# Half-array matmuls for the head pairs, every low half of the FFN and gate weights on VectorE, and rewritten last stages in a hybrid decoder block on 8 cores

## The chip, the cores and the metric

The kernel runs on 8 cores of one Trainium2 chip. The time is the device time in microseconds (us) of the slowest core; here the median of three executions. Each core computes its own 128 of the 1,024 tokens, and for the retention and the attention also what it needs of the 1,024 tokens that end with its own. No data moves between cores.

## The reference, cut to what matters

```python
h = rms_norm(x, g_pre_mix);  z = h @ w_in           # q, k, v, gate (8 heads x 64), c_q 256, c_kv 128, k_pe 32
# retention per head: within = (q k^T * causal decay) v ;  cross = q state ;  state += (k * decay)^T v
y_ret = silu(gate) * group_norm(cross + within)
# MLA: low-rank q and kv, rotary part of 32, causal softmax
x = x + rms_norm(concat(y_ret, y_mla) @ w_o, g_post_mix)
u = causal_depthwise_conv(rms_norm(x, g_pre_ffn) @ w_up, width 3)    # 2 x 2816 columns
x = x + rms_norm((gelu(u[:, :2816]) * u[:, 2816:]) @ w_down, g_post_ffn)
e = (p @ w_ple) * sigmoid(x @ w_ple_gate + b_ple_gate)
x = x + rms_norm(e, g_post_ple)
```

All data is float32, d_model 1024, depth 1.

## The kernel before

Five engines run programs written out by hand and meet at counted semaphores; the order of each program is the order of its code. The stages follow each other: keys, values and latents of the 8 tiles of 128 tokens (line 1470, with `add_state` at 1527 after each of six tiles), the queries and gates of the core's own 130 columns (128 tokens and 2 of halo), attention over 8 heads and a ninth pass for the halo, with the retention's small matmuls set between the heads, then w_o, the FFN, and the gate of the per-layer embedding.

Weights arrive in units of 512 KB in a ring of 10 (`unit`, line 559); unit u is asked for once unit u - 10 is used up. In the FFN a block j of 22 is a gate unit and an up unit (`project`, 16 float32 matmuls of 130 columns, line 1549) and, three blocks later, a down unit (`down`, 6 matmuls of 512 columns, line 1838). Down units and the eight units of `w_ple_gate` are the moving operand, and each is split first: ScalarE rounds it to a high half (`part_hi`, line 980), another engine subtracts for the low half (`part_lo`, GpSimd, line 703; five of the gate's on VectorE, line 1364). The block's product f is made by `norm_up` (VectorE, 1359), two taps (ScalarE, 989), four convolution steps (VectorE, 1373), gelu (ScalarE, 996) and `multiply` (VectorE, 1388 to 1391); `down(j)` waits for f_hi, f_ready and part_lo.

After the last down unit: squares of both halves of the output (`f_sq`, ScalarE 1011), gain (VectorE 1403), the reciprocal root (GpSimd 708, 709), `add_x2` (VectorE 1408), transposes (`turn_x2`, TensorE 1867), copies `x2_hi` and `x2_lo` (ScalarE 1019, VectorE 1413), 96 matmuls of 256 columns (`gate`, 1871), sigmoid, product, norm, store. `keep_warm` issues matmuls of ones (1555) to fill a wait.

A head pair's retention takes `score_slots` (TensorE 1630; two tiles of 130 columns for each of two heads, zero-padded so that the contraction is over 128 rows), `mask_sT` (VectorE 1196) and `retain` (TensorE 1640 and 1643). `score(n)` (lines 1695 to 1701) and `turn_probs` (1711) are head n's scores and transposes.

A float32 matmul stands as two records in the profile, one of the rounded type fp32r as one.

## Time and profile before

| | |
|---|---|
| median of 3 runs | 381.2 us (380.23 to 381.98) |
| profiled execution, its own time | 378.05 us |
| its span on the slowest core (7) | 376.5 us |
| spans of the eight cores | 369.8 to 376.5 us |
| TensorE busy | 356.9 us, 95% of the span |
| VectorE, ScalarE, GpSimd busy | 214.0, 157.9, 131.1 us |
| TensorE's share of the chain that ended last | 77% |
| bytes moved by one core's DMA | 69.43 MB, mean 184 GB/s |

The span runs from the first to the last instruction; 1.5 us of the execution lie around it. A busy TensorE says that matmuls are in flight, not that they go at full rate. Every time below is that of core 7 in the profiled execution.

### The profile page before, as it was taken

What the parts mean: (1) busy time and instruction counts of PE and PEld (TensorE: products, weight loads), DVE (VectorE), ACT (ScalarE), POOL (GpSimd) and SP (SyncE); (2) the same over time, 40 slices, a digit from 0 to 9 for tenths busy, and PEclk for the clock granted to TensorE, in tenths of its full rate; (3) what the DMA queues carried; (4) which work ended last, traced back from release to release, by engine and by line L of the source; (5) the groups of instructions that cost most, each with busy time, mean ns of one, the idle gap of its engine ahead of it and who ended that gap; (6) DMA issues with size and microseconds to landing.
All of it is one profiled execution on the core that took longest, in us unless ns stands there. A gap on an engine that the chain in (4) does not pass through costs nothing.

```text
span 376.5 us, 7304 instructions; the slowest of 8 cores (369.8 to 376.5 us)
## 1 busy us (share of the span) xinstructions
PE 356.9 (95%) x2356; PEld 327.8 (87%) x2356; DVE 214.0 (57%) x446; ACT 157.9 (42%) x327; POOL 131.1 (35%) x135
## 2 busy tenths in 40 slices
PE   6989999999999999999999999999999999996981
PEld 5978899999999998788799989899999999995881
DVE  0689873653420457566570363666656766657774
ACT  4466631460310436554641244344444344354623
POOL 2223773541530900222120000555544354356424
PEclk9999999999999999999999989888888989887798
DMA  6995898203000779100000899999889988988001
GB/s 163 312 329 217 246 322 329 111 3 111 2 0 5 234 227 280 55 0 3 1 2 10 242 307 348 295 331 297 298 285 277 285 297 271 297 279 248 0 2 56
DMA packets 19908, 69.43 MB, mean 184 GB/s; under 512 B 2208, under 2 KB 3616, under 8 KB 19744
## 3 DMA queue, kind: packets, MB, share of 16 engines
q1 hardware_dynamic: 19584, 68.36, 57.1%
q10 hardware_dynamic: 288, 0.61, 0.6%
q8 instruction: 20, 0.33, 0.3%
q14 instruction: 16, 0.13, 0.1%
HBM read 68.44 MB, written 0.52 MB: 183 GB/s over the span
## 4 chain that ended last, share of the span: by engine, by line
PE 77%; issue 6%; DVE 6%; ACT 4%; DMA 3%; SPq 1%; POOL 1%; DVEq 0%; ACTq 0%; POOLq 0%
PE banks L1549 24%; PE banks L1470 21%; PE banks L1838 8%; PE banks L1745 4%; DMA x_raw<-in_x_turned 3%; PE banks L1726 3%; PE banks L1701 3%; PE banks L1711 2%; PE banks L1527 1%; PE banks L1555 1%; PE banks L1816 1%; PE banks L1695 1%; PE banks L1871 1%; DVE part L1364 1%; PE banks L1630 1%
## 5 line engine op out<-in xcount | busy, mean ns | idle before, releaser
L1549 PEld LDWEIGHTS banks<-h_own,unit_ring 128*128 128x128 f32 x864 | 110.2, 206 | 1.7
L1549 PE MATMUL banks<-h_own,unit_ring 128*128 128x130 f32 x864 | 110.9, 291 | 0.0
L1470 PE MATMUL banks<-w_kvl,x_part 128*128 128x336 f32 (+1 forms) x504 | 93.3, 343 | 2.9 <-ACT w_kvl L740 2.8
L1470 PEld LDWEIGHTS banks<-w_kvl,x_part 128*128 128x128 f32 x504 | 82.9, 188 | 11.9 <-issue 4.5
L1373 DVE SCALAR_TENSOR_TENSOR conv_acc<-up_normed,gains,conv_acc 128x128 f32<-128x128 f32 x88 | 48.1, 605 | 27.6 <-ACT conv_acc L989 27.6
L1838 PE MATMUL banks<-part,ffn_inner 128*128 128x512 f32 x88 | 31.0, 447 | 4.0 <-DVE ffn_inner L1388 3.3
L703 POOL TENSOR_TENSOR part<-unit_ring,part 128x1024 fp32r<-128x1024 f32 x10 | 23.6, 2358 | 27.1 <-ACT part L980 27.1
L703 POOL TENSOR_TENSOR part<-unit_ring,part_rows 128x1024 fp32r<-128x1024 f32 x10 | 23.7, 2374 | 24.2 <-ACT part_rows L980 24.2
L695 POOL TENSOR_SCALAR probs<-probs,inverse 128x1024 f32<-128x1024 f32 (+1 forms) x9 | 10.1, 1119 | 54.3 <-DVE inverse L1287 54.3
L996 ACT ACTIVATE gelu<-conv_acc 128x128 f32<-128x128 f32 x22 | 6.8, 310 | 45.8 <-DVE conv_acc L1373 45.8
L1838 PEld LDWEIGHTS banks<-part,ffn_inner 128*128 128x128 f32 x88 | 18.2, 216 | 7.5 <-issue 4.8
L1107 DVE SCALAR_TENSOR_TENSOR rope_products<-banks,rstd_x,rope_cos 128x512 f32<-128x512 f32 x8 | 6.0, 750 | 31.7 <-PE banks L1470 31.2
L989 ACT ACTIVATE conv_acc<-up_normed,gains 128x128 f32<-128x128 f32 x44 | 19.2, 484 | 9.8 <-DVE up_normed L1359 9.7
L771 ACT ACTIVATE lat_raw<-banks,rstd_x 128x160 f32<-128x160 f32 x8 | 3.1, 394 | 47.7 <-PE banks L1470 47.7
L1048 DVE SCALAR_TENSOR_TENSOR w_kvl<-w_raw,w_kvl 128x592 fp32r<-128x592 f32 x16 | 14.1, 894 | 14.1 <-ACT w_kvl L740 14.1
L980 ACT ACTIVATE part<-unit_ring 128x1024 fp32r<-128x1024 f32 x18 | 18.8, 1051 | 6.6 <-DMA unit_ring<-in_units 5.2
L703 POOL TENSOR_TENSOR part_rows<-unit_ring,part 128x1024 fp32r<-128x1024 f32 x5 | 12.2, 2446 | 22.4 <-ACT part L980 22.4
L1838 PE MATMUL banks<-part_rows,ffn_inner 128*128 128x512 f32 x44 | 17.9, 448 | 0.0
L634 POOL TENSOR_SCALAR rstd_lat<-sum_lat 128x1 f32<-128x1 f32 x8 | 2.0, 253 | 44.6 <-ACT lat_junk L772 44.5
L1745 PE MATMUL banks<-mix,unit_ring 128*128 128x130 f32 x128 | 15.5, 278 | 0.0
L1745 PEld LDWEIGHTS banks<-mix,unit_ring 128*128 128x128 f32 x128 | 14.8, 192 | 0.2 <-issue 0.2
L1470 PE MATMUL banks<-w_kvl,x_third 128*128 128x336 f32 (+1 forms) x72 | 13.1, 342 | 0.7 <-ACT v_rows L777 0.7
(233 smaller groups left out, 584.6 us busy)
## 6 DMA issues: line engine op xcount, KB each, us to landing
unit_ring<-in_units SPq DMA_DIRECT2D x98, 512.0 KB, 6.2
w_raw<-in_w_kvl SPq DMA_DIRECT2D x7, 596.0 KB, 13.5
x_row<-in_x_rows SPq DMA_DIRECT2D x8, 512.0 KB, 7.4
x_raw<-in_x_turned SPq DMA_DIRECT2D x6, 512.0 KB, 5.8
row_gains<-in_row_gains SPq DMA_DIRECT2D x1, 1536.0 KB, 16.5
mask_raw<-in_masks SPq DMA_DIRECT2D x1, 640.0 KB, 4.4
consts<-in_consts SPq DMA_DIRECT2D x1, 582.0 KB, 11.0
x_own<-in_x_own SPq DMA_DIRECT2D x1, 520.0 KB, 10.6
```

The costliest lines, as they stand in the source:

```text
L695: pool.tensor_scalar(row, row, m.inverse[0:rows, n:n + 1], 1.0, ALU.mult, ALU.mult).then_inc(s.prob_ready, 1)
L703: pool.tensor_tensor(m.parts[1][i % PARTS], m.ring[:, MOVING[i] % RING, :], m.parts[0][i % PARTS].bitcast(F32), ALU.subtract).then_inc(rea ...
L980: act.activation(m.parts[0][i % PARTS], m.ring[:, u % RING, :], ACT.Copy).then_inc(s.part_hi, 1)
L989: act.activation(m.acc[:, j % 2, i, :], m.up[:, j % 2, i, HALO:OWN], ACT.Identity, scale=m.gains[:, C_TAP2 + c:C_TAP2 + c + 1], bias=m.gai ...
L1048: dve.scalar_tensor_tensor(m.w[1][:, k, cols], m.w_raw[:, k, cols], m.w_in[:, k, 0:1], m.w[0][:, k, cols].bitcast(F32), ALU.mult, ALU.subt ...
L1373: return dve.scalar_tensor_tensor(acc, z[:, i, HALO - back:OWN - back], m.gains[:, tap + c:tap + c + 1], acc, ALU.mult, ALU.add)
L1470: last = pe.matmul(out, m.x[xi][t][:, k, :], m.w[wi][:, k, a:b], start=(k == 0 and xi + wi == 0), stop=(k == KD - 1 and (xi, wi) == end))
L1549: last = pe.matmul(out, w[:, k, :], acts[:, k, :], start=(k == 0), stop=(k == KD - 1))
L1701: last = pe.matmul(out, lat[a], m.lat_T[b][:, cols], start=False, stop=(a == 1))
L1726: last = pe.matmul(ps[:, 6, 0:2 * P], m.lat_parts[a][:, t, :], m.prob_T[b][:, t, :, :], start=(t == 0 and a + b == 0), stop=(t == TILES - ...
L1745: return pe.matmul(ps[:, MIX_BANKS[b // 2], (b % 2) * OWN:(b % 2 + 1) * OWN], w[:, k * P:(k + 1) * P], m.mix[:, k, :], start=(k == 0 and b ...
L1838: last = pe.matmul(ps[:, 4 + c, :], m.f[a][:, j % F_SLOTS, :], column_half(m.parts[b][j % PARTS], c), start=(j == 0 and a + b == 0), stop= ...
```

## The change

In words, engine by engine:

- **TensorE.** `add_state`, `score_slots` and the matmuls of the keys' up-projection (`uk`) are split by head: eight matmuls of 64 stationary and 64 moving columns for four of 128 by 128; and, with a contraction over 64 rows, four of 130 columns for two of 260, and eight of 130 for four of 260. `score_slots(pair)` now makes both tiles of a pair. The first is set one head later; `retain` is called for two pairs at a time, after heads 4 and 5. `keep_warm` after the FFN goes from 10 to 4. The bias of the embedding's gate is added for all four quarters by a matmul with the identity.
- **VectorE** makes all 30 low halves. In block j of the FFN it is set between `norm_up(j)` and the convolution. The sum under the root (`add_total`) moves here from GpSimd, behind a low half; the last quarter of the output too.
- **GpSimd** has no low halves any more and keeps the power, three products and earlier work.
- **ScalarE** loads the tables of gelu and sigmoid by a dummy activation ahead of their first use, takes `cq_sq` ahead of two larger copies, and splits the fourth slice of w_kvl ahead of the third part of x. Four `part_hi` of the gate stand together ahead of the third `x2_hi`.
- **SyncE** asks for `row_gains` (1.5 MB in SBUF) not at the FFN's start but 6 units before its end.

```diff
@@ -37,7 +37,7 @@
 
 WARM_UP = 12
 X1_WAIT = 4
-F_WAIT = 10
+F_WAIT = 4
...
-POOL_GATES = (0, 4, 6)
-
-GATE_TAIL = 3
+GATE_TAIL = 2
...
-SCORE_BANKS = (7, 6, 7, 6, 6, 7, 7, 7)
+SCORE_BANKS = (6, 7)
...
@@ -611,13 +611,13 @@
     sp.wait_ge(s.z_ready, TILES)
     sp.dma_start(m.mask_raw, io.masks).then_inc(s.masks_in, 16)
     for u in range(RING, UNITS):
-        if u == U_FF + RING:
+        if u == U_PGATE + 4:
 
             sp.wait_ge(s.mix_sum, 1)
             sp.dma_start(m.row_gains, io.row_gains.partition_broadcast(P)).then_inc(s.row_gains_in, 16)
         unit(u)
...
+    def rstd_row(n, ready):
+
+        pool.wait_ge(s.total_ready, n + 1)
+        pool.tensor_tensor(m.rstd_row[:, n:n + 1], m.total_row, m.neghalf[:, 0:1], ALU.pow).then_inc(ready, 1)
+
+    pool.wait_ge(s.row_gains_in, 16)
+    rstd_row(0, s.f_rstd)
...
@@ -807,8 +788,8 @@
     split_first(0)
     for k in range(KD):
         split_w(k)
-        if k in (1, 2):
-            split_first(k)
+        if k in (1, 3):
+            split_first((k + 1) // 2)
...
-    act.activation(m.state, ps[:, 6, :], ACT.Copy).then_inc(s.state_copied, 1)
+    act.wait_ge(s.unit_done, U_CQ + KQ)
+    act.activation(m.cq_sq, halves(ps[:, 0, :]), ACT.Square).then_inc(s.cq_sq, 1)
+    act.activation(m.state, ps[:, 6, 0:PAIRS * HEAD_DIM], ACT.Copy).then_inc(s.state_copied, 1)
+    root(ps[:, 5, 0:OWN], s.cq_sum, 2, Q_RANK)
     act.wait_ge(s.lat_ready, TILES)
     act.activation(m.lat_parts[0], m.lat, ACT.Copy).then_inc(s.lat_part_hi, 1)
-    act.wait_ge(s.unit_done, U_CQ + KQ)
-    act.activation(m.cq_sq, halves(ps[:, 0, :]), ACT.Square).then_inc(s.cq_sq, 1)
-    root(ps[:, 5, 0:OWN], s.cq_sum, 2, Q_RANK)
...
-    early = {2: [lambda: copy_o(0)], 5: [lambda: copy_o(2)]}
-    late = {2: [gather_halo], 3: [lambda: copy_o(1)], 5: [lambda: copy_o(3)], 6: [lambda: square_o(0), lambda: square_o(1)]}
+    early = {5: [lambda: copy_o(1)]}
+    late = {2: [gather_halo], 4: [lambda: copy_o(0)], 6: [lambda: square_o(0), lambda: square_o(1)]}
...
         act.activation(column_half(m.x1_rows, c), ps[:, 4 + c, :], ACT.Copy).then_inc(s.x1_rows, 1)
+    own(act.activation(m.lat_junk[:, 0:1], m.ones[:, 0:1], ACT.Gelu_apprx_tanh))
...
     for j in range(FF_TILES):
-        if j >= 1:
+        if 1 <= j < FF_TILES - 1:
             part_hi(j - 1)
-        if j == FF_TILES - 1:
+        tap(j)
+        if j == FF_TILES - 2:
             part_hi(j)
-        tap(j)
-        if j == FF_TILES - 1:
+        gelu(j)
+        if j == FF_TILES - 2:
             part_hi(j + 1)
-        gelu(j)
+            part_hi(j + 2)
     for i in range(FF_TILES + 1, FF_TILES + 3):
...
     for i in range(QUARTERS):
         if i == 2:
-            part_hi(FF_TILES + 5)
-            part_hi(FF_TILES + 6)
+            for n in range(FF_TILES + 4, FF_TILES + KD):
+                part_hi(n)
         act.wait_ge(s.x2_turned, i + 1)
         act.activation(quarter(m.x2_T[0], i), ps[:, i % 2, 0:COLS].rearrange("p (k n) -> p k n", k=2), ACT.Copy).then_inc(s.x2_hi, 1)
-    part_hi(FF_TILES + 7)
+    own(act.activation(m.lat_junk[:, 0:1], m.ones[:, 0:1], ACT.Sigmoid))
...
+    def mask_sT(pair):
+
+        dve.wait_ge(s.sT_done, pair + 1)
+        before = m.consts[:, K_BEFORE:K_BEFORE + 2 * OWN].rearrange("p (t n) -> p t n", t=2)
+        for z in range(2):
+            dve.tensor_tensor(m.s_T[:, pair, :, z * OWN:(z + 1) * OWN], halves(ps[:, SCORE_BANKS[z], :]), before, ALU.mult).then_inc(s.sT_ready, 1)
 
 
...
@@ -1292,9 +1266,9 @@
             dve.wait_ge(s.pT_hi, 2 * n + c + 1)
             dve.tensor_tensor(m.prob_T[1][:, tiles, n % 2, :], src, m.prob_T[0][:, tiles, n % 2, :].bitcast(F32), ALU.subtract).then_inc(s.pT_lo, 1)
 
-    early = {0: [lambda: mask_sT(0)], 1: [lambda: mask_sT(2)], 4: [lambda: mask_sT(6), lambda: mask_sT(7)],
+    early = {1: [lambda: mask_sT(0)], 2: [lambda: mask_sT(1)], 3: [lambda: mask_sT(3)],
              6: [lambda: centre_o(0), lambda: centre_o(1)], 7: [lambda: variance(1)]}
-    late = {0: [lambda: mask_sT(1)], 1: [lambda: mask_sT(3)], 2: [lambda: mask_sT(4), gather_halo, lambda: mask_sT(5)],
+    late = {2: [gather_halo, lambda: mask_sT(2)],
             7: [refine_o, lambda: gate_o(0)], 8: [lambda: gate_o(1)]}
...
@@ -1392,14 +1365,26 @@
 
     for j in range(FF_TILES):
         norm_up(j)
+        if j >= 1:
+            part_lo(j - 1 if j < FF_TILES - 1 else j)
         convolve(j)
         multiply(j)
-    gate_part_lo(1)
+        if j == FF_TILES - 2:
+            part_lo(j)
+    part_lo(FF_TILES)
 
 
     dve.wait_ge(s.row_gains_in, 16)
+
+    def add_total(n, last, rest):
+        dve.tensor_scalar(m.total_row, last, rest, EPS, ALU.add, ALU.add).then_inc(s.total_ready, 1)
+
     for c in range(2):
...
+            part_lo(FF_TILES + 1)
         dve.wait_ge(s.f_sq, c + 1)
+        if c == 1:
+            add_total(0, m.sum_f[:, 1:2], m.sum_f[:, 0:1])
         dve.tensor_tensor(column_half(m.f_gained, c), ps[:, 4 + c, :], column_half(m.row_gains[:, 0, :], c), ALU.mult).then_inc(s.f_gained, 1)
     dve.wait_ge(s.f_gained, 2)
     dve.wait_ge(s.f_rstd, 1)
...
     for i in range(3):
         add_x2(i)
     x2_lo(0)
+    part_lo(FF_TILES + 2)
     add_x2(3)
     x2_lo(1)
-    gate_part_lo(2)
+    part_lo(FF_TILES + 3)
     x2_lo(2)
-    gate_part_lo(3)
+    part_lo(FF_TILES + 4)
     x2_lo(3)
-    gate_part_lo(5)
-    gate_part_lo(7)
-
...
         for pair in range(PAIRS):
-            cols = slice(pair * P, (pair + 1) * P)
-
-            last = pe.matmul(ps[:, 6, cols], m.k_rows[:, t % 3, cols], m.v_rows[:, t % 3, cols], start=(t == 0 and pair == 0),
-                             stop=(t == STATE_TILES - 1), skip_group_check=True)
+            for rows, cols in head_halves(pair):
+
+                last = pe.matmul(ps[rows, 6, pair * HEAD_DIM:(pair + 1) * HEAD_DIM], m.k_rows[:, t % 3, cols], m.v_rows[:, t % 3, cols],
+                                 start=(t == 0 and pair == 0), stop=(t == STATE_TILES - 1), skip_group_check=True)
         last.then_inc(s.state_step, 1)
+
+    def head_halves(pair):
+
+        return [(slice(z * HEAD_DIM, (z + 1) * HEAD_DIM), slice(pair * P + z * HEAD_DIM, pair * P + (z + 1) * HEAD_DIM)) for z in range(2)]
 
...
@@ -1615,32 +1598,32 @@
             pe.wait_ge(s.qp_copied, 1)
             pe.matmul(ps[:, 4, 0:2 * OWN], m.consts[:, K_ROT_MLA:K_ROT_MLA + P], m.qp_raw[:, :, :], start=True, stop=True).then_inc(s.qp_turned, 1)
...
-    def score_slots(n):
...
+    def score_slots(pair):
+
+        if pair == 0:
             pe.wait_ge(s.q_ready, 2)
-        elif n in (5, 6):
-
-            pe.wait_ge(s.o_copied, n - 4)
         else:
 
-            pe.wait_ge(s.sT_ready, n if n in (4, 7) else n - 1)
-        pe.matmul(ps[:, SCORE_BANKS[n], 0:2 * OWN], m.k_T[:, tile, pair * P:(pair + 1) * P], m.q_pad[:, pair, :, :], start=True,
-                  stop=True).then_inc(s.sT_done, 1)
+            pe.wait_ge(s.sT_ready, 2 * pair)
+        for tile in range(2):
+            for z, (rows, _) in enumerate(head_halves(pair)):
+                last = pe.matmul(ps[:, SCORE_BANKS[z], tile * OWN:(tile + 1) * OWN], m.k_T[rows, tile, pair * P:(pair + 1) * P],
+                                 m.q_pad[rows, pair, z, :], start=True, stop=True)
+        last.then_inc(s.sT_done, 1)
 
     def retain(pair):
...
 
-        pe.wait_ge(s.sT_ready, (3, 6, 8, 8)[pair])
-        if pair == 3:
-            pe.wait_ge(s.o_copied, 3)
-        heads = [(slice(z * HEAD_DIM, (z + 1) * HEAD_DIM), slice(pair * P + z * HEAD_DIM, pair * P + (z + 1) * HEAD_DIM)) for z in range(2)]
+        if pair == 0:
+            pe.wait_ge(s.sT_ready, 8)
+        if pair == 2:
+            pe.wait_ge(s.o_copied, 1)
+        heads = head_halves(pair)
...
@@ -1664,11 +1647,15 @@
     uk = take(U_UK)
 
     pe.wait_ge(s.qp_copied, 1)
+    pe.wait_ge(s.qn_ready, 2)
     for pair in range(PAIRS):
-        if pair == 0:
-            pe.wait_ge(s.qn_ready, 4)
-        last = pe.matmul(ps[:, QL_BANKS[pair], 0:2 * OWN], uk[:, pair * P:(pair + 1) * P], m.qn_pad[:, pair, :, :], start=True, stop=True)
-        last.then_inc(s.ql_done, 1) if pair < PAIRS - 1 else last.then_inc(s.unit_done, 1)
+        for z in range(2):
+            rows = slice(z * NOPE, (z + 1) * NOPE)
+            last = pe.matmul(ps[:, QL_BANKS[2 * (pair // 2) + z], (pair % 2) * OWN:(pair % 2 + 1) * OWN], uk[rows, pair * P:(pair + 1) * P],
+                             m.qn[rows, pair, :], start=True, stop=True)
+        if pair == 1:
+            last.then_inc(s.ql_done, 1)
+    last.then_inc(s.unit_done, 1)
...
 
-    retention = {0: [lambda: score_slots(0), lambda: score_slots(1)], 1: [lambda: score_slots(2), lambda: score_slots(3)],
-                 2: [lambda: retain(0), lambda: score_slots(4)], 3: [lambda: score_slots(5), lambda: retain(1)],
-                 4: [lambda: score_slots(6), lambda: score_slots(7)], 5: [lambda: retain(2), lambda: retain(3)],
+    retention = {1: [lambda: score_slots(0)], 2: [lambda: score_slots(1), lambda: score_slots(2)], 3: [lambda: score_slots(3)],
+                 4: [lambda: (retain(0), retain(1))], 5: [lambda: (retain(2), retain(3))],
                  6: [lambda: mean_o(0), lambda: mean_o(1)], 7: [lambda: variance_o(0), lambda: variance_o(1)]}
     def add_mix(b, k):
...
@@ -1869,24 +1855,26 @@
 
     def gate(k, q, a, b):
         return pe.matmul(ps[:, 4 + q, 0:COLS], m.x2_T[a][:, k, :], column_block(m.parts[b][(FF_TILES + k) % PARTS], q),
-                         start=(k == 0 and a + b == 0 and q < QUARTERS - 1), stop=(k == KD - 1 and a == 1))
+                         start=False, stop=(k == KD - 1 and a == 1))
 
     def gate_parts(k):
-        if k in POOL_GATES:
-            pe.wait_ge(s.part_lo, FF_TILES + POOL_GATES.index(k) + 1)
-        else:
-            pe.wait_ge(s.gate_lo, k - sum(n < k for n in POOL_GATES) + 1)
+        pe.wait_ge(s.part_lo, FF_TILES + k + 1)
+
+    def add_bias(q):
+        pe.matmul(ps[:, 4 + q, 0:COLS], m.ident, column_block(m.row_gains[:, 1, :], q), start=True, stop=False)
 
     keep_warm(F_WAIT)
-
     pe.wait_ge(s.row_gains_in, 16)
-    pe.matmul(ps[:, 4 + QUARTERS - 1, 0:COLS], m.ident, column_block(m.row_gains[:, 1, :], QUARTERS - 1), start=True, stop=False)
-    turn_x2(0)
-    turn_x2(1)
-    pe.wait_ge(s.f_gained, 2)
+    add_bias(2)
+    add_bias(3)
+    for q in range(2):
+        pe.wait_ge(s.f_gained, q + 1)
+        pe.wait_ge(s.f_sq, q + 1)
+        add_bias(q)
+        turn_x2(q)
     for k in range(KD - GATE_TAIL):
-        if 1 <= k <= 2:
-            turn_x2(k + 1)
+        if 2 <= k <= 3:
+            turn_x2(k)
         gate_parts(k)
         for a, b in PASSES:
             if k % 2 == 0 and b == 0:
```

The order on TensorE around head 2 of the attention. L1630 (L1610 in the changed kernel) is `score_slots`, L1640 and L1643 `retain`, L1711 (L1698) `turn_probs`, and L1695 (L1682) opens head 3. Before, from the end of `score(2)`:

```order
L1640 MATMUL banks<-q_pad,state 64x130 [waits sT_ready]
L1640 MATMUL banks<-q_pad,state 64x130
L1643 MATMUL banks<-s_T,v_rows 64x130 x4
L1711 MATMUL banks<-consts,probs 128x128 [waits prob_ready]
L1711 MATMUL banks<-consts,probs 128x128 x7
L1630 MATMUL banks<-q_pad,k_T 128x260 [waits sT_ready]
L1695 MATMUL banks<-pe_T,qp_rows 128x512 [waits exp_done]
```

And in the changed kernel, from the same place:

```order
L1610 MATMUL banks<-q_pad,k_T 128x130 [waits sT_ready]
L1610 MATMUL banks<-q_pad,k_T 128x130 x3
L1698 MATMUL banks<-consts,probs 128x128 [waits prob_ready]
L1698 MATMUL banks<-consts,probs 128x128 x7
L1610 MATMUL banks<-q_pad,k_T 128x130 [waits sT_ready]
L1610 MATMUL banks<-q_pad,k_T 128x130 x3
L1682 MATMUL banks<-pe_T,qp_rows 128x512 [waits exp_done]
```

`retain(0)` is gone from here, pair 1 is made ahead of the transposes and pair 2 behind them, and the latter waits for `sT_ready`, which the mask of pair 1 raises.

The order on VectorE from the last block of the FFN to `x2`. L1364 before is `part_lo`, as is L1337 in the changed kernel, where L1364 closes `multiply`; L1403 (L1388 in the changed kernel) is the gain. Before:

```order
L1359 TENSOR_TENSOR up_normed<-banks,norm_own 128x260 [waits unit_done]
L1373 SCALAR_TENSOR_TENSOR conv_acc<-up_normed,gains,conv_acc 128x128 [waits tapped] x2
L1373 SCALAR_TENSOR_TENSOR conv_acc<-up_normed,gains,conv_acc 128x128 [waits conv_step] x2
L1388 TENSOR_TENSOR ffn_inner_101<-gelu,conv_acc 128x128 [waits gelu_done,conv_read,unit_done]
L1389 TENSOR_TENSOR ffn_inner<-gelu,conv_acc 128x128
L1391 TENSOR_TENSOR ffn_inner_102<-ffn_inner,ffn_inner_101 128x128 [waits dve_own,f_hi]
L1364 TENSOR_TENSOR part_113<-unit_ring,part_106 128x1024 [waits part_hi]
L1403 TENSOR_TENSOR ffn_gained<-banks,row_gains 128x512 [waits row_gains_in,f_sq]
L1403 TENSOR_TENSOR ffn_gained<-banks,row_gains 128x512 [waits f_sq]
L1408 SCALAR_TENSOR_TENSOR x_120<-ffn_gained,rstd_row,x_rows 128x256 [waits f_gained,f_rstd,x1_rows]
```

In the changed kernel:

```order
L1333 TENSOR_TENSOR up_normed<-banks,norm_own 128x260 [waits unit_done]
L1337 TENSOR_TENSOR part_rows_111<-unit_ring,part_104 128x1024 [waits part_hi]
L1346 SCALAR_TENSOR_TENSOR conv_acc<-up_normed,gains,conv_acc 128x128 [waits tapped] x2
L1346 SCALAR_TENSOR_TENSOR conv_acc<-up_normed,gains,conv_acc 128x128 [waits conv_step] x2
L1361 TENSOR_TENSOR ffn_inner_101<-gelu,conv_acc 128x128 [waits gelu_done,conv_read,unit_done]
L1362 TENSOR_TENSOR ffn_inner<-gelu,conv_acc 128x128
L1364 TENSOR_TENSOR ffn_inner_102<-ffn_inner,ffn_inner_101 128x128 [waits dve_own,f_hi]
L1337 TENSOR_TENSOR part_112<-unit_ring,part_105 128x1024 [waits part_hi]
L1388 TENSOR_TENSOR ffn_gained<-banks,row_gains 128x512 [waits row_gains_in,f_sq]
L1337 TENSOR_TENSOR part_113<-unit_ring,part_106 128x1024 [waits part_hi]
L1380 TENSOR_SCALAR total_row<-sum_f 128x1 [waits f_sq]
L1388 TENSOR_TENSOR ffn_gained<-banks,row_gains 128x512
```

A low half (L1337) now stands behind `norm_up`, another behind `multiply`, and a third between the two gains, ahead of the sum L1380 for which GpSimd waits.

The order on SyncE of `row_gains` among the units. Before:

```order
L612 DMA mask_raw<-in_masks 128x1280
L559 DMA unit_ring<-in_units 128x1024 x24
L617 DMA row_gains<-in_row_gains 128x3072
L559 DMA unit_ring<-in_units 128x1024 x64
L621 DMA out<-out_rows 128x256 x4
```

In the changed kernel:

```order
L612 DMA mask_raw<-in_masks 128x1280
L559 DMA unit_ring<-in_units 128x1024 x84
L617 DMA row_gains<-in_row_gains 128x3072
L559 DMA unit_ring<-in_units 128x1024 x4
L621 DMA out<-out_rows 128x256 x4
```

It has moved past 60 units.

## Rows read from the trace of the kernel before

**Rows 1.** Timeline, first tiles: start, us, engine, line, records [idle before, releaser]

```profile
17.70 0.63 ACT L746 ACTIVATE x_part<-x_raw 128x512 fp32r<-128x512 f32 x1 [2.53 <-DMA x_raw<-in_x_turned]
...
20.24 1.38 DVE L1048 SCALAR_TENSOR_TENSOR w_kvl<-w_raw,w_kvl 128x592 fp32r<-128x592 f32 x1 [2.52 <-ACT w_kvl L740]
```

**Rows 2.** Chain that ended last, in order of time: start, us, line

```profile
51.28 0.89 PE banks L1527 x8
...
172.34 0.37 PE banks L1640 x4
172.71 0.44 PE banks L1643 x8
...
202.24 1.75 PE banks L1734 x16
...
333.99 1.54 PE banks L1838 x6
...
346.98 2.90 PE banks L1838 x6
349.88 3.61 PE banks L1555 x20
```

**Rows 3.** Timeline, compressed queries

```profile
128.49 0.69 PE L1535 MATMUL banks<-cq_sq,ones 128*128 128x130 f32 x4 [0.59 <-ACT cq_sq L842]
```

**Rows 4.** Timeline, heads 1 to 3 of the attention

```profile
154.62 0.47 PE L1695 MATMUL banks<-pe_T,qp_rows 128*128 128x512 f32 x1
...
155.83 0.75 DVE L1196 TENSOR_TENSOR s_T<-banks,consts 128x260 f32<-128x260 f32 x2
...
157.41 1.22 DVE L1281 TENSOR_REDUCE neg_top<-banks 128x1 f32<-128x1024 f32 x1
...
158.76 0.58 PE L1695 MATMUL banks<-pe_T,qp_rows 128*128 128x512 f32 x1
```

**Rows 5.** Timeline, first block of the FFN

```profile
232.31 1.14 DVE L1373 SCALAR_TENSOR_TENSOR conv_acc<-up_normed,gains,conv_acc 128x128 f32<-128x128 f32 x4 [1.09 <-ACT conv_acc L989]
...
238.67 0.52 PE L1838 MATMUL banks<-part,ffn_inner 128*128 128x512 f32 x1 [0.73 <-POOL part_rows L703]
```

**Rows 6.** Timeline, last block of the FFN

```profile
339.22 0.43 DVE L1359 TENSOR_TENSOR up_normed<-banks,norm_own 128x260 f32<-128x260 f32 x1 [0.77 <-PE banks L1549]
...
340.79 5.32 DVE L1373 SCALAR_TENSOR_TENSOR conv_acc<-up_normed,gains,conv_acc 128x128 f32<-128x128 f32 x4 [1.14 <-ACT conv_acc L989]
...
343.04 2.39 POOL L703 TENSOR_TENSOR part<-unit_ring,part 128x1024 fp32r<-128x1024 f32 x1
343.24 0.43 PE L1838 MATMUL banks<-part_rows,ffn_inner 128*128 128x512 f32 x1
```

**Rows 7.** Groups by line and shape: busy us, mean ns of one

```profile
L1364 DVE TENSOR_TENSOR part<-unit_ring,part 128x1024 fp32r<-128x1024 f32 x3 | 3.6, 1215 | 0.0
```

**Rows 8.** DMA issues in 205:245 us, then 320:376 us: count, KB, median us to landing

```profile
unit_ring<-in_units SPq DMA_DIRECT2D x22, 512.0 KB, 10.9
row_gains<-in_row_gains SPq DMA_DIRECT2D x1, 1536.0 KB, 16.5
...
unit_ring<-in_units SPq DMA_DIRECT2D x13, 512.0 KB, 5.5
```

**Rows 9.** Timeline, from the FFN's end to the last gate matmul

```profile
352.02 3.38 DVE L1408 SCALAR_TENSOR_TENSOR x<-ffn_gained,rstd_row,x_rows 128x256 f32<-128x256 f32 x3 [0.56 <-POOL rstd_row L709]
...
354.91 1.72 PE L1871 MATMUL banks<-part,x_T 128*128 128x256 f32 x12 [0.36 <-ACT x_T L1019]
...
367.80 0.64 PE L1871 MATMUL banks<-part,x_T 128*128 128x256 f32 x4
```

**Rows 10.** Timeline, first output block

```profile
371.95 1.99 DVE L1449 SCALAR_TENSOR_TENSOR out_rows<-ple_gained,rstd_row,x 128x256 f32<-128x256 f32 x3 [1.11 <-POOL rstd_row L709]
```

**Rows 11.** Windows: us; PE, PEld, DVE, ACT, POOL busy; granted clock; DMA share; GB/s

```profile
320.00:330.00 10.00, 10.00 (x66) 9.47 (x65) 5.99 (x16) 3.93 (x8) 3.42 (x3) 0.81 0.93 293
...
346.00:352.00 6.00, 5.02 (x17) 4.43 (x18) 3.41 (x7) 4.91 (x9) 0.87 (x2) 0.50 0.12 50
```

137 lines of the change are left out of this document (48 added, 89 removed).

## The prediction, made blind

> **What bounds the kernel now.** I read the profile in this order: the cores, to see that the slowest is some per cent behind the others; the busy times, where TensorE stands at 95% and nothing else above 57%; the chain that ended last, where the projections and the FFN's matmuls follow each other almost without a break; and then the timeline of each place that the change touches. From the third tile to the FFN TensorE waits for under 2 us in all, so there a matmul more or less moves the end by its own length. The waits stand at four places: the first tiles, where VectorE was idle for 2.52 us until ScalarE, itself held for 2.53 us by the third part of x, had split a slice of weights [rows 1]; 0.59 us at the compressed queries [rows 3]; 0.73 us at the first down unit [rows 5]; and the end of the FFN. There the last down unit but one ends at 343.67, the last starts at 346.98 [rows 2, 6]. The cause is in the same rows: four convolution steps take 5.32 us while GpSimd makes low halves, and 1.14 us in the first block, where it makes none [rows 5, 6]. The wait is paid twice: the granted clock falls from 0.81 to 0.50, that is the lower level of 1.2 GHz [rows 11], and the last down unit takes 2.90 us for 1.54 [rows 2].
>
> **The change, term by term**, against the profiled execution's 378.05 us (span 376.5).
>
> *1. First tiles, -1.2.* The fourth slice of weights no longer queues behind the third part of x. VectorE can start its low half up to 2.5 us before 20.24 [rows 1], but the next slice has an arrival of its own, which VectorE then meets earlier. I choose 1.2, about half, between 0 (the slice has itself not landed) and 2.5.
>
> *2. `add_state`, +1.4.* Eight records take 0.89 us [rows 2]. They become sixteen with half the columns on both sides. No row shows that shape. The nearest is `retain`'s, 64 stationary by 130 moving: 0.44 us for eight, 0.055 each. That may be two halves side by side, or the load of 64 columns; rows of 16 moving columns with 128 stationary still take 0.109 each (16 in 1.75) [rows 2], so I take it for the load, which 64 moving columns don't shorten: 16 x 0.055 = 0.88. Going over to half the array costs too: the four records of `retain` that come first take 0.37 us where 4 x 0.055 makes 0.22 [rows 2]. I take 0.25 for in and out. 0.88 + 0.25 - 0.89 = 0.24, six times: +1.4. Bounds: half the pace-time and no switch, 6 x (0.44 - 0.89) = -2.7; in and out at 0.15 each, +1.7.
> The Trainium skill, "TensorEngine Tiling (Array Packing)", says under Theoretical Speedup that a dimension of 64 or less gives up to 2x, and under Key Properties that changing the tiling mode drains the engine. The second agrees with the 0.15 us of the row; by the first this term would be negative, which is the second rival below.
>
> *3. Compressed queries, -0.7.* `cq_sq` goes ahead of two copies on ScalarE, and the 0.59 us [rows 3] and the restart of the weight loads go.
>
> *4. Attention, +1.8.* What is saved on `uk` is lost: `score(2)` can't start before the exponentials of head 0, at 154.62 [rows 4], and the work between there and the queries on VectorE and ScalarE is the same. From there: before, 4.14 us to `score(3)` at 158.76 [rows 4], with `retain(0)` and one tile's slots in between. Now the slots of pair 2 wait for pair 1's mask, which stands on VectorE behind `top(2)`: 157.41 + 1.22 = 158.63, plus 0.75 for two mask operations [rows 4], 159.4. With the slots (eight records of 130 columns, 0.44 at 0.055, 0.88 at 0.11, and 0.25 for the switch) `score(3)` starts at about 160.2, 1.4 late. Queued behind that wait are the scores and all that follows. A second, short wait of the same sort comes ahead of pair 3: 0.3. What is left after that is about equal (three slots of 0.44 and three `retain` of 0.81 [rows 2], against one pair and four `retain` in two visits): +0.1. Bounds +1.0 and +2.6.
>
> *5. Start of the FFN, -0.7.* The table of gelu is loaded early and the low half takes 1.2 us [rows 7] on VectorE for GpSimd's 2.4 [rows 6]; the 0.73 us [rows 5] go.
>
> *6. The 22 blocks, 0.* VectorE has per block 0.43 (norm) [rows 6], 1.2 (low half) [rows 7], 1.14 (convolution) [rows 5], 0.5 for gelu and about 1.0 for `multiply`, 4.3 us; the tap wait of 1.09 us [rows 5] covers most of the low half. TensorE needs 5.0 to 5.8 us. What hides it is that margin and the lag of three blocks. Without the cover the excess would be paid 22 times. GpSimd being idle, no convolution step is slowed.
>
> *7. End of the FFN and gate, -4.7.* The last block on VectorE: up unit done 339.2, norm, low half, convolution, gelu, product: f_hi at 339.3 + 0.4 + 1.2 + 1.15 + 0.4 + 0.4 = 342.9, before TensorE is there at 343.67 [rows 6]. So the last down unit follows at once and takes 1.6: it ends at 345.3 for 349.88 [rows 2]. From there to the first `add_x2` it was 2.14 us (352.02 [rows 9]); a low half of 1.2 now stands between the gains, partly beside the second square: 3.2, 348.5. `turn_x2` then starts at once, where 20 records of ones held TensorE until 353.49 [rows 2]; the first gate matmul comes at about 350 for 354.91 [rows 9]. From then on VectorE is the one waited for. From 348.5 it has four adds of 0.45 (they took 3.38 for three beside GpSimd [rows 9]), four `x2_lo` of 0.4, six low halves of 1.2 [rows 7] and a wait of some 1.2 us for the third `x2_hi`, behind four high halves of 1.05 on ScalarE: 12.0, 360.5. Then 21 gate matmuls at 0.12 each [rows 9]: 363.0. Before: 367.80 + 0.64 = 368.44 [rows 9]. That is -5.4. TensorE again has idle stretches before `x2`, of 1 to 2 us; the clock may fall to 0.50 as it did [rows 11], and then the first 3 us of gate work take 6, half of it hidden behind VectorE. I take 0.7 of the 1.4: -4.7.
>
> *8. Last stage, -0.6.* From the last gate matmul to the first output block it was 3.5 us (371.95 [rows 10]). The bias no longer passes VectorE, the sigmoids no longer queue, and the output steps lose GpSimd's presence (1.99 us for three [rows 10]); the stores, one after another, hide the fourth step.
>
> Sum: -1.2 + 1.4 - 0.7 + 1.8 - 0.7 + 0 - 4.7 - 0.6 = -4.7 us, 373.35 of 378.05, 0.9876. Of the median of 381.2: **376.5 us**.
>
> **The rivals.**
> *The row gains land late (ends slower).* `row_gains` is asked for at about 335.8, 9.5 us before the gain needs it at 345.4. At the FFN's start it took 16.5 us [rows 8]. With that, the gain would start at 352.3, 6.9 late: -4.7 + 6.9 = +2.2, 383.4 us. Against it: units around it took 10.9 us there and take 5.5 at the end [rows 8], so the queue ahead was twice as long, and 5.5 + (16.5 - 10.9) = 11.1 at most; counted in bytes, 1.2 MB ahead and 1.57 MB of its own at 0.29 MB/us (293 GB/s [rows 11]) make 9.4. It decides from a landing of 14.3 us on. At 11.1, 1.6 is lost: 378.1 us, a case of its own.
> *Halves run truly side by side.* `add_state` at 0.44 + 0.25 for 0.89 gives -1.2 for +1.4, the slots 0.3 less: 373.6 us. For it: `retain`'s 0.055 is half of 0.11. Against: the 16-column rows.
> *VectorE and the clock bind the gate harder*: the full clock loss and low halves waiting for ScalarE in the gate, another 1.5 us: 378.0 us.
> *The change doesn't free the last block*, because the 5.32 us come from something else than GpSimd: -4.7 + 4.6 = 0, 381.2 us. Against it: the steps are 1.14 where GpSimd is idle, on the same data. Or VectorE can't hold the block's pace when TensorE is at full clock; that too costs us where it saved: 382 to 385.
>
> **How the numbers follow.** Forecast 0.40; halves side by side 0.20 (373.6); gate bound harder or gains 1.6 late 0.22 (378); several terms at their worse bounds, -1 us or less in all, 0.07 (380.5); last block not freed 0.05 (381.2); late gains or overloaded VectorE 0.06 (383 and more). Half a per cent, 1.9 us, is what a measurement here can tell from no change: faster means under 379.3, slower over 383.1. Faster 0.81, same 0.13, slower 0.06. The range takes in the second rival with terms 1 and 4 at their better bounds, and the cases up to 380.5: 372.4 to 380.6 us. The likeliest case's own range is 375.0 to 378.0.
>
> **What would show it.** No wait of TensorE at the last down unit, and convolution steps of about 1.15 us per four in all blocks; the first gate matmul 13 us or less after the last up unit; `add_state` at 1.1 us (0.7 for the second rival); a wait of TensorE for a mask ahead of `score(3)`; a landing time of `row_gains` near 9.5 us. The forecast is wrong if the end of the FFN is reached at another distance from the last block than this, or if the gate's low halves come later than worked out.

## The result, and the profile after

| | before | changed |
|---|---|---|
| median of 6 runs, us | 381.51 (380.23 to 382.01) | 377.44 (376.37 to 379.0) |
| ratio, 95% interval | | 0.9888, 0.9865 to 0.9911 |
| profiled execution: time, longest span | 378.05, 376.5 (core 7) | 376.37, 374.8 (core 4) |
| VectorE, GpSimd busy, us | 214.0, 131.1 | 217.2, 68.3 |

Faster by 4.1 us; forecast was 4.7. The sum came out, but not all of its terms. Ratios, and the medians from the chips of after_again and after_third, leave out executions in which one die was granted a lower clock than the other and took over 1% longer; on the chip of before_again nearly all were such, whatever the kernel, and none is left out. Between the two profiled executions lie only 1.7 us: from the first down unit to the last up unit core 4 took 102.87 us and core 7 before 100.45, at a mean granted clock of 0.84 and 0.87. First the cores of the changed kernel, span and mean granted clock; core 4 is the slowest, and its rows are used below.

```profile
core 4: 374.8 us, clock 0.921
...
core 7: 369.8 us, clock 0.935
```

What TensorE waited for on core 4: line, releaser, us in total, times, longest.

```profile
PE banks L1449 <- ACT w_kvl L721: 2.1, 1, 2.1
PE banks L1864 <- DMA row_gains<-in_row_gains: 2.0, 1, 2.0
PE banks L1682 <- ACT probs L881: 2.0, 1, 2.0
...
PE banks L1610 <- DVE s_T L1172: 1.3, 2, 1.0
PE banks L1853 <- DVE x L1393: 1.3, 1, 1.3
```

The 3.3 us without work ahead of the last down unit [rows 2, 6] are gone, and so are the waits of 0.59 [rows 3] and 0.73 [rows 5]. Two new ones have come: 2.0 us for `row_gains` behind the FFN and, in the attention, 1.3 us for the slots' masks (L1610). The 2.0 us for the exponentials of head 0 (L1682) are what the shorter `uk` and the slots moved out of there leave, as forecast: time saved ahead of `score(2)` that can't be used. The wait for slices of w_kvl at the start is left (2.1 us; on core 7 before it was 2.8). The chain of the changed kernel has these two pieces (start, us), of which the first answers to 51.28 in [rows 2]:

```profile
50.38 0.61 PE banks L1506 x16
...
336.33 13.04 DMA row_gains<-in_row_gains
```

`add_state` takes 0.61 us for 0.89, and the gains took 13.04 us to land where I had counted 9.4. Next the timeline of core 4 in the first tiles, which answers to [rows 1]: ScalarE's high half of the fourth slice, and VectorE's first piece of its low half.

```profile
16.34 1.29 ACT L721 ACTIVATE w_kvl<-w_raw 128x1184 fp32r<-128x1184 f32 x1 [1.83 <-DMA w_raw<-in_w_kvl]
...
17.73 0.83 DVE L1023 SCALAR_TENSOR_TENSOR w_kvl<-w_raw,w_kvl 128x592 fp32r<-128x592 f32 x1 [0.45 <-ACT w_kvl L721]
```

The slice no longer waits for the third part of x, but for its own transfer (1.83 us). The timeline of core 4 from the scores of head 2 (the first row) to those of head 3 (the last), which answers to [rows 4]:

```profile
153.83 0.47 PE L1682 MATMUL banks<-pe_T,qp_rows 128*128 128x512 f32 x1 [1.96 <-ACT probs L881]
...
157.76 0.75 DVE L1172 TENSOR_TENSOR s_T<-banks,consts 128x260 f32<-128x260 f32 x2
...
158.66 0.72 PE L1610 MATMUL banks<-q_pad,k_T 64*128 64x130 f32 x8 [0.96 <-DVE s_T L1172]
...
159.30 0.50 PE L1682 MATMUL banks<-pe_T,qp_rows 128*128 128x512 f32 x1
```

5.47 us for the 4.14 before: TensorE stands idle for 0.96 us ahead of `score_slots` until the mask L1172 is made, and the scores queue behind it, as the order had shown. The end of the FFN on core 4, which answers to [rows 6] and [rows 9]; the last up unit ends at 340.11:

```profile
340.21 0.43 DVE L1333 TENSOR_TENSOR up_normed<-banks,norm_own 128x260 f32<-128x260 f32 x1 [0.71 <-PE banks L1532]
...
341.69 1.14 DVE L1346 SCALAR_TENSOR_TENSOR conv_acc<-up_normed,gains,conv_acc 128x128 f32<-128x128 f32 x4
...
343.26 0.29 DVE L1361 TENSOR_TENSOR ffn_inner<-gelu,conv_acc 128x128 fp32r<-128x128 f32 x1 [0.43 <-PE banks L1824]
...
345.98 0.43 PE L1824 MATMUL banks<-part,ffn_inner 128*128 128x512 f32 x1
...
349.50 2.17 PE L1864 MATMUL banks<-row_gains,consts 128*128 128x256 f32 x6 [2.02 <-DMA row_gains<-in_row_gains]
349.53 0.69 DVE L1388 TENSOR_TENSOR ffn_gained<-banks,row_gains 128x512 f32<-128x512 f32 x1 [4.17 <-DMA row_gains<-in_row_gains]
350.13 1.22 DVE L1337 TENSOR_TENSOR part<-unit_ring,part 128x1024 fp32r<-128x1024 f32 x1
...
352.35 1.27 DVE L1393 SCALAR_TENSOR_TENSOR x<-ffn_gained,rstd_row,x_rows 128x256 f32<-128x256 f32 x3 [0.28 <-POOL rstd_row L703]
```

The four convolution steps take 1.14 us for 5.32, f_hi is made 3.4 us after the up unit, and the last down unit follows without a wait; it ends at 346.41. Then VectorE is idle for 4.17 us and TensorE for 2.02 us, both for `row_gains`, and behind the first gain a low half (350.13) stands in the way of the second. The two windows on core 4 from the asking for `row_gains` to its landing, and the part of it in which nearly all packets moved were those of `row_gains` (columns as in [rows 11]):

```profile
336.33:349.37 13.04, 11.15 (x61) 9.88 (x59) 7.10 (x17) 8.05 (x14) 0.00 (x0) 0.82 0.93 258
342.36:346.33 3.97, 3.97 (x17) 3.31 (x16) 2.39 (x6) 2.82 (x5) 0.00 (x0) 0.81 0.98 214
```

### The profile page after: what moved, and what is told of

It is laid out like the page before. It is cut to its first block, busy times and chain, and to the rows that moved or that the text cites. A ratio compares the mean times of both kernels' runs of the same rounds, so it can differ in the third digit from the quotient of the medians.

```text
span 374.8 us, 7412 instructions; the slowest of 8 cores (369.5 to 374.8 us)
## 1 busy us (share of the span) xinstructions
PE 357.1 (95%) x2422; PEld 327.7 (87%) x2422; DVE 217.2 (58%) x471; ACT 156.6 (42%) x325; POOL 68.3 (18%) x105
## 4 chain that ended last, share of the span: by engine, by line
PE 85%; DMA 5%; DVE 4%; issue 2%; ACT 2%; DVEq 0%; SPq 0%; POOLq 0%; POOL 0%; ACTq 0%
PE banks L1449 29%; PE banks L1532 27%; PE banks L1824 7%; PE banks L1731 4%; DMA row_gains<-in_row_gains 3%; PE banks L1713 3%; PE banks L1857 3%; PE banks L1698 2%; PE banks L1688 2%; DMA x_second<-in_x_turned 1%; PE banks L1802 1%; DVE neg_top L1255 1%; PE banks L1506 1%; PE banks L1590 1%; ACT probs L881 1%
## 5 line engine op out<-in xcount | busy, mean ns | idle before, releaser
L1532 PEld LDWEIGHTS banks<-h_own,unit_ring 128*128 128x128 f32 x864 | 112.1, 209 | 1.7
L1532 PE MATMUL banks<-h_own,unit_ring 128*128 128x130 f32 x864 | 112.9, 294 | 0.0
L1449 PE MATMUL banks<-w_kvl,x_part 128*128 128x336 f32 (+1 forms) x504 | 94.6, 348 | 2.1 <-ACT w_kvl L721 2.1
L1449 PEld LDWEIGHTS banks<-w_kvl,x_part 128*128 128x128 f32 x504 | 84.8, 192 | 10.6 <-issue 2.8
L1346 DVE SCALAR_TENSOR_TENSOR conv_acc<-up_normed,gains,conv_acc 128x128 f32<-128x128 f32 x88 | 25.1, 346 | 1.4 <-ACT conv_acc L967 1.4
L1337 DVE TENSOR_TENSOR part<-unit_ring,part 128x1024 fp32r<-128x1024 f32 x13 | 15.9, 1221 | 6.3 <-ACT part L958 6.3
L958 ACT ACTIVATE part_rows<-unit_ring 128x1024 fp32r<-128x1024 f32 x12 | 12.5, 1054 | 11.7 <-DMA unit_ring<-in_units 11.3
L1337 DVE TENSOR_TENSOR part<-unit_ring,part_rows 128x1024 fp32r<-128x1024 f32 x12 | 14.7, 1222 | 4.7 <-ACT part_rows L958 4.7
L1333 DVE TENSOR_TENSOR up_normed<-banks,norm_own 128x260 f32<-128x260 f32 x22 | 9.4, 427 | 11.2 <-PE banks L1532 11.0
L1267 DVE TENSOR_TENSOR probs_T<-banks,probs_T 128x512 fp32r<-128x512 f32 x16 | 10.3, 685 | 9.3 <-ACT probs_T L892 9.3
```

What stands on the lines that cost most here:

```text
L958: act.activation(m.parts[0][i % PARTS], m.ring[:, u % RING, :], ACT.Copy).then_inc(s.part_hi, 1)
L1267: dve.tensor_tensor(m.prob_T[1][:, tiles, n % 2, :], src, m.prob_T[0][:, tiles, n % 2, :].bitcast(F32), ALU.subtract).then_inc(s.pT_lo, 1)
L1337: dve.tensor_tensor(m.parts[1][i % PARTS], m.ring[:, MOVING[i] % RING, :], m.parts[0][i % PARTS].bitcast(F32), ALU.subtract).then_inc(s.pa ...
L1346: return dve.scalar_tensor_tensor(acc, z[:, i, HALO - back:OWN - back], m.gains[:, tap + c:tap + c + 1], acc, ALU.mult, ALU.add)
L1449: last = pe.matmul(out, m.x[xi][t][:, k, :], m.w[wi][:, k, a:b], start=(k == 0 and xi + wi == 0), stop=(k == KD - 1 and (xi, wi) == end))
L1532: last = pe.matmul(out, w[:, k, :], acts[:, k, :], start=(k == 0), stop=(k == KD - 1))
```

## The experiments

Twelve runs on three more chips, each with its own runs of the kernel before (382.73, 372.68 and 371.45 us). The chips differ in the clock that they granted, so the table under before_again sets stretches of one core beside each other at the same clock. A stretch without a wait repeats to 0.05 us across cores and chips.

The chip of before_again granted in most executions 0.81 in the FFN to some of the cores and full clock to the others. The median spans there, of the cores whose mean clock was 0.89 to 0.93 (in the profiled executions these ran the FFN at 0.81) and of those over 0.96 (these ran it at full clock):

| us, all executions | before | state_by_half | slots_spread | gains_early |
|---|---|---|---|---|
| FFN at 0.81 | 380.3 | 380.1 | 375.5 | 374.9 |
| FFN at full clock | 366.0 | 360.0 | 356.3 | 357.8 |

**before_again: what the clock does.** No edit.

> The kernel before, unchanged, for its clock in more executions. In its profile cores 0 to 3 had a mean granted clock of 0.955 and took 96.5 to 97.3 us from the first down unit to the last up unit, cores 4 to 7 0.936 and 100.4 to 100.8; the changed kernel had 0.93 on all cores and 100.3 to 102.9. Theory 1, the clock is the chip's and not the change's: in most executions the kernel before also has about 0.935 on its slowest die, that stage takes 100 to 101 us there, and the ratio is 1.00. Theory 2, the change costs clock because TensorE waits less: the kernel before stays at 0.945 to 0.955 in undisturbed executions, and some 2 us of what the change saves are given back in the FFN.

382.76 us for 382.73. Windows in the middle of the FFN, core 0 and then core 5 of this one execution (columns as in [rows 11]):

```profile
240.00:320.00 80.00, 80.00 (x524) 76.47 (x524) 46.86 (x120) 32.37 (x60) 35.12 (x16) 0.81 0.88 277
```

```profile
240.00:320.00 80.00, 80.00 (x615) 75.83 (x614) 51.06 (x135) 36.33 (x67) 39.25 (x17) 1.00 1.00 334
```

A clock of 0.81 on the one die, 1.00 on the other, 277 and 334 GB/s. From the first down unit to the last up unit it takes 105.51 us at 0.81 and 89.67 at full clock, and the time is that of the slowest core. The changed kernel takes exactly the same at each: 105.51 (cores 0 to 3 of slots_spread, whose code is the changed kernel's behind the scores) and 89.69 (all eight cores of after_again). Theory 1 holds on these chips: the work takes the same at the same clock, and both clocks are granted to either kernel. Term 6 is nothing. Whether the change had a part in the lower clock of the first result (0.84 on core 4 for 0.87 on core 7) no run on that chip shows. The Trainium skill, "TensorE: Matmul & The Clock Gate", Part 1, describes a limiter that takes a whole die to 13/16 of its clock; the 0.81 on all cores of one die agrees. By the same passage it acts once three cores of a die run dense matmuls; here the four cores of the other die, in the same program, stayed at 1.00. What the change is worth depends on that clock:

| stretch of TensorE, us (median of cores) | before, 0.81 | changed, 0.81 | before, full | changed, full |
|---|---|---|---|---|
| over the six `add_state` | 71.22 | 70.42 | 71.22 | 70.42 |
| first query projection to first scores | 26.17 | 24.99 | 26.17 | 24.99 |
| over all scores | 39.5 | 41.3 | 39.5 | 41.3 |
| FFN's start to first down unit | 18.30 | 18.29 | 17.86 | 16.18 |
| first down unit to last up unit | 105.51 | 105.51 | 89.67 | 89.69 |
| last up unit to end of last down unit | 8.86 | 6.30 | 13.0 | 7.04 |
| that to the first gate matmul | 4.09 | 6.27 | 4.8 | 7.54 |
| gate | 15.76 | 13.60 | 13.8 | 12.90 |
| last gate matmul to the end of the span | 7.8 | 6.9 | 8.1 | 6.9 |

(Before: cores 0 to 3 and 4 to 7 of before_again. Changed, full: after_again. Changed, 0.81: cores 0 to 3 of slots_spread. On these chips every core ran the first two stretches at full clock. The changed kernel's number over the scores is that of the cores that kept full clock there, in the five runs with its order.) The differences sum to -3.6 us at 0.81 and -7.2 at full clock. The two chips that ran at full clock measured more, -8.3 and -9.2. Part of the rest may be that the column "before, full" comes from a die whose neighbour ran at 0.81: its cores took 364.6 to 367.1 us, and on the chip of after_again, with all eight at full clock, the kernel before took 368.7 at the median of cores. No trace of that was taken, so I can't place it in a stretch.

The scores hold a cost that I had not thought of. Behind the wait of 2.0 us for the exponentials of head 0 the granted clock fell from 1.00 to 0.50, the lower of its two levels (1.2 GHz), for 3.4 us on 22 of the 40 cores of the five runs with the changed order (after_again, after_third, state_by_half, gains_early, pool_low). Core 3 and core 0 of after_again, the same window:

```profile
153.50:156.50 3.00, 3.00 (x9) 2.30 (x8) 1.80 (x4) 1.21 (x2) 1.40 (x2) 0.50 0.00 0
```

```profile
153.50:156.50 3.00, 3.00 (x23) 2.31 (x22) 2.27 (x5) 1.20 (x2) 1.42 (x2) 1.00 0.00 0
```

The cores where it fell took 41.5 to 42.4 us over the scores, the others 41.3. It fell on no core of the kernel before nor of the runs with the slots spread, where at most 0.3 us of that wait are left; nor on any of the first result, though the wait was there.

**after_again and after_third: the changed kernel on those chips.**

> The changed kernel, unchanged, on the same chip as the three that follow, so that they have a time to stand against. Theory: 0.989 of the kernel before again, about 378.4 us where that one has 382.7; the stretches of TensorE are those of its first profile but for the clock, with 24.99 us from the first query projection to the first scores and 41.3 us or more over the scores, and TensorE waits for the row gains on the slowest core. Rival, the first measurement was flattered by the clock: a ratio of 0.993 or above.

> The changed kernel, unchanged, as what the three others of this chip stand against. Its ratio to the kernel before was 0.989 where the slowest core ran the FFN at a granted clock of 0.81 and 0.979 where it ran it at full clock. Expected again: 0.976 to 0.991, by the clock that this chip grants.

364.42 of 372.68 us, ratio 0.9786 (0.9758 to 0.9814), and 362.22 of 371.45 us, 0.9767 (0.9740 to 0.9793). The slowest core's mean clock was 0.98 to 0.99 there, for 0.92 in the first result. The gain is twice as large on these chips. Core 0 of after_third waited for the gains even longer, and core 3 of after_again, the slowest, for 5.0 us:

```profile
PE banks L1864 <- DMA row_gains<-in_row_gains: 3.9, 1, 3.9
```

**state_by_half: do halves run side by side?**

```diff
-        for pair in range(PAIRS):
-            for rows, cols in head_halves(pair):
+        for z in range(2):
+            for pair in range(PAIRS):
+                rows, cols = head_halves(pair)[z]
```

> The changed kernel, with the order of the sixteen records of add_state changed: all pairs of the one half of the columns, then all of the other, so that no two neighbours lie in different halves of the array. In the changed kernel sixteen records take 0.61 us. Theory, that neighbours in different halves run side by side: without such neighbours sixteen take 0.9 to 1.2 us, and the stretch over the six tiles grows by 2 us or more. Rival, that each record costs the load of its 64 columns and the order is of no account: 0.61 us still, and no change in time.

The chain on core 1, the same sixteen records:

```profile
50.51 0.90 PE banks L1506 x16
```

0.90 us for 0.61, and the stretch over six tiles 72.10 us for 70.42, on every core. Halves that alternate overlap, and without that the sixteen cost what eight full ones did. Within one half a record starts every 0.058 us in both orders; in the changed kernel the other half's record starts 0.007 us after it. The theory that I had taken in term 2 falls. The stretch also gives the price of going over: records of the same length (0.90 for 0.89), and yet the stretch has 0.88 us more than before; less 0.06 for the records, that is 0.14 for each of six visits. The time, 382.82 us, is 0.1 from the kernel before.

**slots_spread: the masks' wait.**

```diff
-    early = {1: [lambda: mask_sT(0)], 2: [lambda: mask_sT(1)], 3: [lambda: mask_sT(3)],
+    early = {0: [lambda: mask_sT(0)], 1: [lambda: mask_sT(1)], 2: [lambda: mask_sT(2)], 3: [lambda: mask_sT(3)],
-    late = {2: [gather_halo, lambda: mask_sT(2)],
+    late = {2: [gather_halo],
...
-    retention = {1: [lambda: score_slots(0)], 2: [lambda: score_slots(1), lambda: score_slots(2)], 3: [lambda: score_slots(3)],
+    retention = {0: [lambda: score_slots(0)], 1: [lambda: score_slots(1)], 2: [lambda: score_slots(2)], 3: [lambda: score_slots(3)],
```

> The changed kernel, with one pair's slots after each of heads 0 to 3 and each mask behind the same head's maximum. Theory: the waits of 0.96 and 0.36 us for the masks go; from the scores of head 2 to those of head 3 it takes 4.2 us for 5.5, the stretch from the first to the last scores falls from 41.2 to about 39.6, and the kernel is 1.3 to 1.6 us faster than the changed one (ratio to before 0.985). Rival: the exponentials hold the scores back anyway, and the waits only move to the next scores: under 0.5 us gained.

Timeline on core 1: scores of head 2, one pair's slots, scores of head 3:

```profile
151.13 0.47 PE L1682 MATMUL banks<-pe_T,qp_rows 128*128 128x512 f32 x1 [0.28 <-ACT probs L881]
...
153.26 0.72 PE L1610 MATMUL banks<-q_pad,k_T 64*128 64x130 f32 x8
...
154.76 0.48 PE L1682 MATMUL banks<-pe_T,qp_rows 128*128 128x512 f32 x1
```

3.63 us for 5.47, and the stretch over the scores is 39.41 us for 41.3 to 42.4. The masks' waits account for 1.3 us of that. The rest is from the other thing that the edit does: the slots of pair 0 now fill the wait for the exponentials of head 0, of which 0.28 us are left for 1.96, at the price of a new wait of 0.7 us ahead of the slots. 378.41 us of 382.73. The changed kernel wasn't run on that chip; state_by_half less its 1.68 us gives an estimate of 381.1, only 1.6 us under the kernel before. The slowest core of state_by_half had the longest scores (42.4 us) and 7.25 us to the first gate matmul together. By the medians of cores, less the same 1.68, the change is worth an estimated 1.9 us at 0.81 and 7.7 at full clock there.

**gains_early: the gains' wait, and its price at full clock.**

```diff
-        if u == U_PGATE + 4:
+        if u == U_FF + RING:
```

> The changed kernel, with the row gains asked for where they were before, at the FFN's start. In the changed kernel they took 13.0 us to land and TensorE waited 1.4 to 2.9 us for them on six of eight cores, none on two. Theory: the wait goes, the stretch from the last down unit to the first gate matmul falls from 7.5 (median of cores) to 5.6 us as on the two cores without it, and the kernel is 1.5 to 2 us faster than the changed one (ratio to before 0.984). Rival: the first square and the first gain set that stretch anyway, or the transfer of 1.5 MB now holds up the first units of the FFN: under 0.5 us gained.

377.31 us of 382.73. Of the waits for `x2` and the gains there is left on core 1 (FFN at 0.81):

```profile
PE banks L1853 <- DVE x L1393: 0.9, 1, 0.9
```

The stretch to the first gate matmul is 4.64 us for 6.27. At full clock the picture is another: its cores 2 to 7 took 7.98 to 10.81 us over the last block, where 7.04 is usual.

**both: the two together.** Edit: the last two.

> The changed kernel with the row gains asked for at the FFN's start and the slots spread over heads 0 to 3, that is the edits of the two runs before, together. Alone the first gave 377.31 us and the second 378.41, and the second still had the late gains on its slowest cores. Theory: the two add up, each alone being worth 1.1 to 1.9 us: 375.5 us, ratio to before 0.981. Rival: one covers the other, 377 us.

This chip ran the FFN at full clock: 362.20 us, 0.9718 (0.9690 to 0.9747), for 364.42 of the changed kernel. The slots' 1.9 us are there (39.45). By the stretches the early gains cost at least what they save: 4.67 us for 7.54 to the first gate matmul, but 10.0 for 7.04 over the last block and 90.6 for 89.69 before it. TensorE's waits at the down units on core 3:

```profile
PE banks L1824 <- DVE part L1337: 2.3, 2, 1.9
...
PE banks L1824 <- DVE ffn_inner L1361: 1.5, 1, 1.5
```

1.5 MB asked for early come out of the ring's lead, and at full clock, where the DMA engines are busy all the time (share 0.99 to 1.00 in the middle of the FFN), the queue doesn't win it back: ScalarE waited for units of the FFN and the gate for 19 to 24 us in all, for 13 to 20 in after_again.

**best: 12 units earlier, not 60, and the low half moved.**

```diff
-        if u == U_PGATE + 4:
+        if u == U_PGATE - 8:
...
     part_lo(FF_TILES)
+    part_lo(FF_TILES + 1)
...
-            part_lo(FF_TILES + 1)
```

> As the last one, with two more edits: the row gains are asked for 12 units earlier than in the changed kernel, not 60, and the low half that stood between the two gains stands ahead of the first, where VectorE was idle for 1.15 us. Theory: the sum under the root is ready 1.1 us earlier, the first row of x2 and the first gate matmul too, and the time falls by 1.0 us against the last one: 374.5 us, ratio 0.978. Rival: the matmuls with the bias and the ones keep TensorE until then anyway, and the clock takes the rest: 0 to 0.3 us.

364.17 us, 0.9765 (0.9742 to 0.9789): 2.0 us slower than the last one, whose spread slots it keeps. The low half's move gave 0.46 us (4.21 us to the first gate matmul for 4.67), but the last block took 12.0 us and the stretch before it 91.6. The nearer to the end, the less time there is to win the lead back; ScalarE on core 3 waited for one unit alone for 8.7 us:

```profile
ACT part L958 <- DMA unit_ring<-in_units: 18.4, 8, 8.7
```

**split and split_lo: half a megabyte less.** The slots are spread as in slots_spread. The gains stay where the changed kernel has them, but the third row goes last; and, in the second, with best's move of the low half.

```diff
-            sp.dma_start(m.row_gains, io.row_gains.partition_broadcast(P)).then_inc(s.row_gains_in, 16)
+            sp.dma_start(m.row_gains[:, 0:2, :], io.row_gains[0:2].partition_broadcast(P)).then_inc(s.row_gains_in, 16)
         unit(u)
+    sp.dma_start(m.row_gains[:, 2:3, :], io.row_gains[2:3].partition_broadcast(P)).then_inc(s.row_gains_last, 16)
...
+    pool.wait_ge(s.row_gains_last, 16)
...
+    dve.wait_ge(s.row_gains_last, 16)
```

> The changed kernel with the slots spread as before, and the row gains asked for in two pieces: the first two rows (1 MB in SBUF) at the same unit as in the changed kernel, the third row, which is needed only at the end, behind the last unit. Theory, that what holds the first gain is the queue of bytes (1.2 MB ahead, 1.5 MB of its own and the units asked for behind it, at 0.29 MB/us): half a megabyte less brings the landing from 13.0 to 11.0 us, the wait of 2 us at the first gain goes to 0.5 or less, and with the slots (1.5 us) the kernel is 3 us faster than the changed one. Rival: the landing is set by the number of descriptors or by the units behind it, and stays at 13: only the 1.5 us of the slots.

> As the last one, with the low half that stood between the two gains ahead of the first. Theory: the sum under the root is ready 1.1 us earlier, and TensorE waits 0.5 to 0.9 us less for the first row of x2: 0.5 to 0.9 us faster than the last one. Rival: the gains' landing or the bias matmuls set the first row of x2, and nothing is gained.

split: 358.32 us of 371.45, 0.9651 (0.9627 to 0.9674), 3.9 us under the changed kernel, some 1.9 of it by the slots. split_lo: 356.51 us, 0.9608 (0.9583 to 0.9634), 5.7 us under the changed kernel and the fastest of all. The first two rows landed in 8.9 to 11.1 us in split, where the three of after_third took 10.9 to 14.0. On core 0 of split_lo, the two pieces:

```profile
row_gains<-in_row_gains SPq DMA_DIRECT2D x1, 1024.0 KB, 10.5
...
row_gains<-in_row_gains SPq DMA_DIRECT2D x1, 512.0 KB, 11.3
```

and these waits of TensorE are left there behind the last down unit:

```profile
PE banks L1856 <- DVE x L1395: 0.7, 1, 0.7
...
PE banks L1867 <- DMA row_gains<-in_row_gains: 0.6, 1, 0.6
```

Over the last block split_lo takes 6.76 us and to the first gate matmul 4.22. The low half was worth 0.46 us of stretch again; that the time fell by 1.8 is more than I can show from one profile of each.

**pool_beside: GpSimd at work beside VectorE.** The run both, and this:

```diff
+    pool.wait_ge(s.x1_rows, 2)
+    for i in range(FF_TILES + 2):
+        pool.wait_ge(s.part_hi, i + 1)
+        own(pool.tensor_tensor(m.out, m.x1_rows, m.x1_rows, ALU.subtract))
```

> As the run with both edits, but GpSimd subtracts two rows of 128 by 1024 in each block of the FFN (24 in all, into a tile that is written again later), as long as the low halves that it made before; nothing waits for them. VectorE still makes all low halves. Theory, that GpSimd's presence is what made the four convolution steps take 5.3 us in the last block: they take 3 us and more again, TensorE waits 3 us or more at the last down unit as before, and the kernel is 3 us slower or more; if VectorE's 4.3 us for a block grow beyond TensorE's 5.0 in every block, up to 35 us slower. Rival, that the wait went because of the new order on VectorE and ScalarE alone: steps of 1.14 us and no change in time.

378.93 us, 1.0171 (1.0144 to 1.0198): 16.7 us over the run both, of which 5.1 lie between the first down unit and the last up unit and 10.0 in the last block. Core 1, one block: GpSimd's subtraction, `norm_up`, the low half; and TensorE's longest wait later:

```profile
328.69 1.89 POOL L708 TENSOR_TENSOR out_rows<-x_rows 128x1024 f32<-128x1024 f32 x1 [3.42 <-ACT part_rows L962]
328.72 0.42 DVE L1337 TENSOR_TENSOR up_normed<-banks,norm_own 128x260 f32<-128x260 f32 x1
329.06 2.61 DVE L1341 TENSOR_TENSOR part<-unit_ring,part_rows 128x1024 fp32r<-128x1024 f32 x1
...
344.47 0.76 PE L1828 MATMUL banks<-part_rows,ffn_inner 128*128 128x512 f32 x1 [4.18 <-DVE part L1341]
```

The low half takes 2.61 us for 1.22; it ends 1.09 us after GpSimd's does (330.58), so it got nearly nothing done beside it. `norm_up`, which reads a bank, takes its usual 0.42. The convolution steps, which I had expected at 3 us and more, stay at 1.13 but for the third block and the last but one (2.8): in this order it is the low half that meets GpSimd. The Trainium skill, "SBUF — State Buffer", section "SBUF: two separate sides", calls the port pair of the two engines an exclusive lock that is held for a whole instruction, and names VectorE's operations with two SBUF inputs among those that need it; both rows agree.

**pool_low: the FFN's low halves back on GpSimd.**

```diff
+    for i in range(FF_TILES):
+        pool.wait_ge(s.part_hi, i + 1)
+        pool.tensor_tensor(m.parts[1][i % PARTS], m.ring[:, MOVING[i] % RING, :], m.parts[0][i % PARTS].bitcast(F32),
+                           ALU.subtract).then_inc(s.part_lo, 1)
...
-        if j >= 1:
-            part_lo(j - 1 if j < FF_TILES - 1 else j)
...
-        if j == FF_TILES - 2:
-            part_lo(j)
+    dve.wait_ge(s.part_lo, FF_TILES)
```

> The changed kernel with one part undone: the low halves of the 22 down units are made by GpSimd, as before; the gate's eight stay on VectorE, and all else is as changed. Theory, that moving them is what freed the last block: TensorE's wait of 3 us and more at the last down unit is back, four convolution steps take 4 us or more there, from the last up unit to the last down unit it takes 8.9 us or more at a clock of 0.81 and 12 or more at full clock (6.3 and 7.0 in the changed kernel), and the kernel is 2.5 to 5.5 us slower than the changed one. Rival, that the early table load and the earlier high halves did it: within 1 us of the changed kernel.

363.52 us, 0.9797 (0.9769 to 0.9824): only 1.3 us over the changed kernel of the same chip, below what I expected. Core 0, the last block but one and the last down unit:

```profile
322.30 4.25 DVE L1350 SCALAR_TENSOR_TENSOR conv_acc<-up_normed,gains,conv_acc 128x128 f32<-128x128 f32 x4 [0.74 <-ACT conv_acc L971]
...
323.67 2.47 POOL L707 TENSOR_TENSOR part<-unit_ring,part_rows 128x1024 fp32r<-128x1024 f32 x1 [0.20 <-ACT part_rows L962]
...
332.02 0.77 PE L1825 MATMUL banks<-part,ffn_inner 128*128 128x512 f32 x1 [2.75 <-DVE ffn_inner L1365]
```

The mechanism is as expected, one block early: four steps of 4.25 us beside GpSimd's low half in the last block but one (2.01 in the last), and TensorE's wait back at 2.75 us; the last block takes 10.9 us for 6.45. But 4.4 us for 8.2 are then enough from there to the first gate matmul: while TensorE waited for f, the gains landed. Freeing the last block is worth 4.5 us at full clock, and 3.8 of them turn into the wait for `row_gains`. To the first down unit it takes 16.9 us for 16.3. These three differences sum to 1.3 us.

## Why the prediction was right, and where its steps were not

The time lies 0.9 us from the forecast and in the likeliest case's own range, by errors of both signs, so that it came this near is in part luck: of the clock too, for where all cores had full clock the same change was worth 8 to 9 us. Measured terms by the table, at 0.81 (the FFN of the slowest core in the first result lies nearer to it). In the first result's own two executions, core 4 for core 7 before, the stretches of the table moved by -0.1, -0.5, +1.8, -1.7, +2.4, -4.5, +3.1, -0.2 and -1.2 us, and the first `add_state` came 0.8 us earlier. The first two are smaller than in the table because the clock of core 4 had fallen to 0.81 for some us in both (mean 0.98 and 0.97), which that of core 7 had not.

1. *First tiles, -1.2:* wrong, about 0. VectorE did start earlier, but I let the next slices follow; each waits for its own transfer (1.83 us above). TensorE still waits 2.1 us for w_kvl, and reaches the first `add_state` at 50.1 us for 50.0 (medians of the cores).
2. *`add_state`, +1.4:* wrong in sign, -0.8. The step that failed is the choice of the load as the price, from rows with 16 moving columns and a full array, so that sixteen records would stand one after another: they took 0.61 us, not 0.88. The rival of halves side by side was right in its mechanism; six times (0.61 - 0.89 + 0.14) is -0.8.
3. *Compressed queries, -0.7:* right in kind, -1.2 by the stretch to the first scores; I had written off what `uk` saves.
4. *Attention, +1.8:* right, +1.8 over the scores, and up to 1.1 more on the cores whose clock fell behind the wait for head 0's exponentials, which was put at nothing. Wait (0.96, and 0.36 at pair 3) and place were read from the order; slots_spread took all of it back.
5. *FFN's start, -0.7:* the wait went, but the stretch changed by 0 at a clock of 0.81 and by -1.7 at full clock; 0.6 of that is the low halves' move, by pool_low.
6. *The 22 blocks, 0:* right at both clocks.
7. *FFN's end and gate, -4.7:* half. The freed block is right (6.30 us for my 6.1, from the up unit), and pool_beside and pool_low show the cause. Where the gains were early, the first gate matmul comes 4.64 us later for my 4.7. What failed is the bound of 11.1 us on the gains' landing: they took 13.0, and core 4 paid 2.0 us of waiting. On core 7, which didn't wait for them, the way from the up unit to the last gate matmul is 24.8 us for my 24.5; on core 4 27.8. Counted by packets, 3.36 MB moved on core 4 in these 13.0 us: 1.13 ahead of the gains (I had 1.2), 1.57 of their own, and 0.66 of the units asked for behind them, which I had left out; that alone makes 11.6 us at 0.29 MB/us, an estimate. The other 1.5 us are the rate, 0.258 MB/us, and 0.214 while little but the gains moved. Why it was lower, and whether the units behind held the gains up or only filled idle engines, isn't shown. Nor does the count of bytes explain split: 0.5 MB less is 1.8 us at 0.29 MB/us, and the median landing fell by 3.7 us against after_third. The gate itself took the time forecast but for another reason: TensorE set its pace, not VectorE, which it waited for by 0.5 us at most.
8. *Last stage, -0.6:* -0.9.

The lower end of the range, 372.4, doesn't follow from what the prediction says goes into it: 373.6 less the 1.3 that is left to term 1's better bound and at least 0.5 of term 4's is 371.8 or lower. And the sum of term 7 for VectorE is 11.8, not 12.0. Neither decides anything.

The wait for the gains was a rival in the prediction (a loss of 1.6 us at 11.1), put at too small a chance: it came on 6 of 8 cores. That VectorE can't hold the pace was rightly put last.

## What to carry to other kernels

A wait that goes uncovers what lay hidden in it: before freeing a stage, list what lands or is made during the wait, and whether it was early because of it. The landing time worked out from the bytes ahead and a mean rate was too short here (9.4 us for 13.0): leave a margin, and ask first for only the part that is needed first. VectorE's operations with two inputs in SBUF and GpSimd's subtractions from SBUF took turns here: such help is free only where VectorE has nothing of that kind to do. And compare two kernels at the same granted clock, stretch by stretch: the same change was worth 1.1% on one chip and over 2% on two others.

## What was not expected of the hardware

- Sixteen matmuls of 64 by 64 columns take 0.61 us when neighbours lie in different halves of the array and 0.90 when all of one half come first; going to half the array and back costs 0.14 us a visit.
- The same FFN takes 89.7 or 105.5 us by the die's granted clock (1.00 or 0.81), and the bytes decide with it: at full clock (334 GB/s) 1.5 MB more ahead of the last units cost 3.0 us in the last block of both and 1.4 (median) in that of gains_early, at 0.81 (277 GB/s) nothing (6.30 us).
- Behind an idle stretch of 2.0 us in the attention, TensorE's granted clock fell to 0.50 for 3.4 us on 22 of 40 cores, and cost up to 1.1 us; it fell on none of the 64 cores where at most 0.3 us of that idle time were left.
